# The bias of a neighbourhood attention: loaded as one table, or as 64 tiles from rows stored in DRAM

### What is the reference?

```python
def first_block(x, mem, ...):
    for i in range(DEPTH):                                   # DEPTH = 2
        y = swiglu(x, ffn_w_gate[i, 0], ffn_w_up[i, 0], ffn_w_down[i, 0])
        x = layer_norm(ALPHA * x + 0.5 * y, ...)
        y = mixer_ab(x, ...) if i % 2 == 0 else mixer_c(x, c_w_in[j], c_w_out[j], c_rpb[j])
        x = layer_norm(ALPHA * x + y, ...)
        y = memory_attn(x, mem, ...)
        x = layer_norm(ALPHA * x + y, ...)
        y = swiglu(x, ffn_w_gate[i, 1], ...)
        x = layer_norm(ALPHA * x + 0.5 * y, ...)

def mixer_c(h, w_in, w_out, rpb):                            # rpb: 16 heads x 15 x 31
    rows = S // GRID_W                                       # 4 rows of 64 columns
    kh, kw = min(NA_KH, rows), NA_KW                         # 4 rows, 16 columns are seen
    col_start = jnp.clip(col - kw // 2, 0, GRID_W - kw)
    ...
    def row_block(r):
        dr = rs + jnp.arange(kh) - r                         # row of the key less row of the query
        bias = rpb[:, dr[None, :, None] + NA_KH - 1, dc[:, None, :] + NA_KW - 1]
        s = jnp.einsum('bwhd,bawjhd->bhwaj', q_r, k_nb).astype(jnp.float32) * scale
        s = s + bias.astype(jnp.float32)[None]
        p = jax.nn.softmax(s.reshape(B, C_HEADS, GRID_W, kh * kw), axis=-1)
        ...
```

### Which lines change?

It replaces the copies of the whole table by rows stored per head, and the construction of each head's bias by loads of finished windows that are masked in place.

`store_tables` and its one transfer in ffn00 go. `store_skew(h)` writes, for one head, 7 relative rows x 64 copies of 127 numbers (508 bytes) from `c_rpb` into DRAM; heads 0 to 7 stand ahead of ffn10's gate pieces of chunk 2 and heads 8 to 15 ahead of those of chunk 3. `load_bias(g)` loads four heads' bias in 16 transfers, each of 64 partitions x 4 rows of 64 numbers, into one of two buffers. Groups 0 and 1 stand ahead of ffn10's gate pieces of chunks 4 and 5; groups 2 and 3 stand after the key weights and ahead of the output projection's weights, and wait until VectorE has used the last head of the group two before (heads 3 and 7). GpSimd adds the mask in place for four heads at once, two instructions of 128x1024 for a group, and a head waits for its group's mask. `columns` is now taken with its row tile m, not tile 0.

```diff
-        self.rel = net.part(E, 16, self.REL)
-        self.bias = net.part(E + 16 * self.REL, 4, MT, S)
+        self.bias = net.part(E, 2, MT, 4 * S)
...
-        net.skew = net.nc.dram_tensor("table_copies", (GRID_W, 16 * self.TABLE), F32, kind="Internal").ap()
+        net.skew = net.nc.dram_tensor("bias_rows", (16, 7, GRID_W, self.LINE), F32, kind="Internal").ap()
...
-                self.store_tables()
                 net.issue_before(("ffn00", "gate", 2, 0), since)
             else:
                 self.load_norm(5)
-                self.load_bias()
+                for h in range(8):
+                    self.store_skew(h)
                 net.issue_before(("ffn10", "gate", 2, 0), since)
+                since = len(net.stream)
+                for h in range(8, 16):
+                    self.store_skew(h)
+                net.issue_before(("ffn10", "gate", 3, 0), since)
+                for g in range(2):
+                    since = len(net.stream)
+                    self.load_bias(g)
+                    net.issue_before(("ffn10", "gate", 4 + g, 0), since)
...
                 st["c_k"] = net.plan_proj("c_k", w[:, D:2 * D], blocks(D), KT, split=True)
+                self.load_bias(2)
+                self.load_bias(3)
                 st["mix_out"] = net.plan_proj("c_out", ins["c_w_out"][0], blocks(D), KT)
...
-    TABLE = 15 * 31
-    REL = 5 * 31 + GRID_W
-
-    def store_tables(self):
+    def load_bias(self, g):
...
+        net = self.net
+        after = [("c", "biased", 4 * (g - 1) - 1)] if g >= 2 else []
+        after = after + [("loaded", ("skew", 15))]
+        skew = net.skew
+        for m in range(MT):
+            for r2 in range(2):
+                r = 2 * m + r2
+                for h in range(4):
+                    at = ((4 * g + h) * 7 + 3 - r) * GRID_W * self.LINE + GRID_W - 1
+                    src = bass.AP(skew.tensor, at, [[self.LINE - 1, GRID_W], [GRID_W * self.LINE, 4], [1, GRID_W]])
+                    dst = self.bias[64 * r2:64 * r2 + 64, g % 2, m, h * S:(h + 1) * S]
+                    net.load_param(("bias", g, m, r2, h), dst.rearrange("p (r w) -> p r w", r=4), src, after,
+                                   topic=f"loaded_bias{g % 2}")
+
+    LINE = 2 * GRID_W - 1
+
+    def store_skew(self, h):
...
         rpb = net.ins["c_rpb"]
-        width = 16 * self.TABLE // 15
-        src = bass.AP(rpb.tensor, 0, [[0, GRID_W], [width, 15], [1, width]])
-        dst = bass.AP(net.skew.tensor, 0, [[16 * self.TABLE, GRID_W], [width, 15], [1, width]])
-        net.load_param("table_copies", dst, src)
-
-    def load_bias(self):
...
-        net = self.net
-        for r2 in range(2):
-            src = bass.AP(net.skew.tensor, (5 - r2) * 31 + 15, [[16 * self.TABLE - 1, GRID_W], [self.TABLE, 16], [1, self.REL]])
-            net.load_param(("bias", r2), self.rel[64 * r2:64 * r2 + 64], src, [("loaded", "table_copies"), ("x", 2, 1)],
-                           topic="loaded_bias")
+        src = bass.AP(rpb.tensor, h * 465 + 4 * 31 + 15 - (GRID_W - 1), [[31, 7], [0, GRID_W], [1, self.LINE]])
+        net.load_param(("skew", h), net.skew[h], src, topic="bias_rows_stored")
...
-                bias=self.bias[:, h % 4], need=[("masked", h)]))
+                bias=self.bias[:, h // 4 % 2, :, :].rearrange("p m (h k) -> p m h k", h=4)[:, :, h % 4, :],
+                need=[("masked", h // 4)]))
...
-                pool.wait_ge(*pool.at(("loaded", ("bias", 1))))
-                columns = net.const("columns", MT, S)[:, 0, :].rearrange("p (r w) -> p r w", r=4)
-                for h in range(16):
-                    if h >= 4:
-                        pool.wait_ge(*pool.at(("c", "biased", h - 4)))
+                for g in range(4):
+                    pool.wait_ge(*pool.at(("loaded", ("bias", g, MT - 1, 1, 3))))
                     for m in range(MT):
-                        first = self.rel[:, h, (2 - 2 * m) * 31:(2 - 2 * m) * 31 + GRID_W]
-                        rows = bass.AP(first.tensor, first.offset, [list(first.ap[0]), [31, 4], [1, GRID_W]])
-                        inst = pool.raw.tensor_tensor(self.bias[:, h % 4, m].rearrange("p (r w) -> p r w", r=4), rows, columns, ALU.add)
-                    inst.then_inc(*pool.mark("bias_masked", ("masked", h)))
+                        b = self.bias[:, g % 2, m, :].rearrange("p (h k) -> p h k", h=4)
+                        inst = pool.raw.tensor_tensor(b, b, widen(net.const("columns", MT, S)[:, m, :], 1, 4), ALU.add)
+                    inst.then_inc(*pool.mark("bias_masked", ("masked", g)))
```

### What does the profiler show before the change?

The page is one execution under the profiler, slowest core; times in us unless marked ns, Lnnn a source line. Parts: engine busy times, 40 slices in busy tenths (PEclk is TensorE's granted clock), DMA queues, the critical chain, the costliest instruction groups (busy, mean ns, idle before and its releaser), DMA issues.

```text
span 3413.9 us, 33408 instructions
## 1 busy us (share of the span) xinstructions
PE 3144.5 (92%) x14288; PEld 2355.1 (69%) x14288; DVE 1573.2 (46%) x1875; ACT 1040.8 (30%) x1220; POOL 105.3 (3%) x109
## 2 busy tenths in 40 slices
PE   7996999999999999887898899979897999999999
PEld 5874567878775678544854687537744888888887
DVE  3456135454552354356631543367414544544444
ACT  3433124334441243122001442130102443443343
POOL 0001000000010000000000000000000000000000
PEclk9998999999999999998899999978998999999999
DMA  7541345565524454433023354430041555555554
GB/s 268 175 153 38 136 136 175 179 206 182 166 99 136 136 185 166 141 105 115 1 70 126 114 199 152 149 118 25 14 148 62 174 178 179 186 182 188 185 173 148
DMA packets 226576, 483.82 MB, mean 142 GB/s; under 512 B 11678, under 2 KB 45086, under 8 KB 225982
## 3 DMA queue, kind: packets, MB, share of 16 engines
q1 hardware_dynamic: 226048, 478.03, 41.5%
q10 hardware_dynamic: 380, 3.66, 0.4%
HBM read 476.94 MB, written 2.95 MB: 141 GB/s over the span
## 4 chain that ended last, share of the span: by engine, by line
PE 81%; DVE 10%; DMA 4%; ACT 3%; issue 1%; POOL 1%; SPq 0%; ACTq 0%; DVEq 0%; POOLq 0%
PE psum L352 18%; PE psum L349 17%; PE psum L351 16%; PE psum L350 16%; PE psum L1898 2%; PE psum L1974 2%; PE psum L470 2%; PE psum L1885 2%; PE psum L712 2%; PE psum L687 1%; PE psum L555 1%; DMA weight_ring<-in_moe_wd 1%; PE psum L1871 1%; ACT weight_high_halves L338 1%; PE psum L697 1%
## 5 line engine op out<-in xcount | busy, mean ns | idle before, releaser
L344 DVE TENSOR_TENSOR weight_ring_low_halves<-weight_ring,weight_high_halves 128x2048 fp32r<-128x2048 f32 (+1 forms) x346 | 741.7, 2151 | 887.0 <-ACT weight_high_halves L338 886.9
L349 PE MATMUL psum<-weight_high_halves,stage_area_halves 128*128 128x512 f32 (+2 forms) x2616 | 1009.9, 386 | 38.8 <-DVE stage_area_halves L461 23.2
L351 PE MATMUL psum<-weight_high_halves,stage_area_halves 128*128 128x512 f32 (+2 forms) x2616 | 1000.1, 382 | 0.0
L350 PE MATMUL psum<-weight_ring_low_halves,stage_area_halves 128*128 128x512 f32 (+2 forms) x2616 | 999.6, 382 | 0.0
L338 ACT ACTIVATE weight_high_halves<-weight_ring 128x2048 fp32r<-128x2048 f32 (+1 forms) x346 | 622.7, 1806 | 808.9 <-PE psum L351 387.9
L352 PE MATMUL psum<-weight_ring,stage_area 128*128 128x512 f32 (+2 forms) x1600 | 668.7, 578 | 8.5 <-issue 5.8
L349 PEld LDWEIGHTS psum<-weight_high_halves,stage_area_halves 128*128 128x128 f32 x2616 | 497.9, 190 | 137.1 <-DVE stage_area_halves L461 26.3
L351 PEld LDWEIGHTS psum<-weight_high_halves,stage_area_halves 128*128 128x128 f32 x2616 | 497.3, 190 | 98.6
L350 PEld LDWEIGHTS psum<-weight_ring_low_halves,stage_area_halves 128*128 128x128 f32 x2616 | 497.1, 190 | 92.9
L352 PEld LDWEIGHTS psum<-weight_ring,stage_area 128*128 128x128 f32 x1600 | 303.2, 192 | 359.2 <-issue 354.3
L451 ACT ACTIVATE stage_area<-psum 128x512 f32<-128x512 f32 (+2 forms) x126 | 72.2, 579 | 670.7 <-PE psum L352 371.3
(11 more groups left out here) (244 smaller groups left out, 2262.9 us busy)
## 6 DMA issues: line engine op xcount, KB each, us to landing
weight_ring<-in_ffn_w_down SPq DMA_DIRECT2D x44, 1024.0 KB, 5.0
weight_ring<-in_ffn_w_gate SPq DMA_DIRECT2D x40, 1024.0 KB, 5.2
weight_ring<-in_ffn_w_up SPq DMA_DIRECT2D x40, 1024.0 KB, 5.1
weight_ring<-in_moe_wd SPq DMA_DIRECT2D x40, 1024.0 KB, 5.0
weight_ring<-in_w_in SPq DMA_DIRECT2D x36, 1024.0 KB, 5.0
weight_ring<-in_moe_wg SPq DMA_DIRECT2D x32, 1024.0 KB, 5.2
weight_ring<-in_moe_wu SPq DMA_DIRECT2D x32, 1024.0 KB, 5.2
weight_ring<-in_mem_w_kv SPq DMA_DIRECT2D x16, 1024.0 KB, 5.2
```

Source lines behind the costliest of these rows:

```text
L344: v.raw.tensor_tensor(self.low_half(name), self.in_slot(name), self.high_half(name), ALU.subtract).then_inc(*v.mark("low_halves", ("halves ...
L349: pe.raw.matmul(out, a[1], w[0], start=start, stop=False)
L350: pe.raw.matmul(out, a[0], w[1], start=False, stop=False)
L351: return pe.raw.matmul(out, a[0], w[0], start=False, stop=stop)
```

### How long did it take before?

| | us |
|---|---|
| median of 3 runs | 3410.03 |
| lowest, highest | 3408.98, 3415.73 |
| the profiled execution | 3415.73 |
| its span, first to last instruction | 3413.9 |

### What was predicted before the run?

The matmul engine, busy 92% of the span, bounds the kernel; other work costs only where it makes that engine wait. Terms -6.0 + 56.5 + 0 + 7.4 = 57.9 us on 3410 gave 3468 us, range 3422 to 3512.

### Did it help?

Run time went up by 1.6%.

| | us |
|---|---|
| kernel before, median of 4 runs | 3410.36 (3408.98 to 3415.73) |
| changed kernel, median of 4 runs | 3464.49 (3459.01 to 3471.31) |
| ratio, 95% interval | 1.0156 (1.0133 to 1.0181) |
| the changed kernel's profiled execution, its span | 3465.63, 3463.8 |

The change makes the kernel 54 us slower. The prediction was 58 us. The two profiled spans differ by 49.9 us; before's profiled execution is the slowest of its four.

A forecast was written before the change was run, and what follows sets the result against it.

The forecast's parts named there:

- The copy leaves the first FFN: First FFN, chunk 2: gate weights come 4.8 us sooner, wait 3.6 instead of 8.39 us, half the 2.4 spared; gain 6.0.
- The stores: Second layer's first FFN: two batches of 37.6 us on 7 engines delay gate weights of chunks 2 and 3; +56.5 us.
- The free times of 9.85 and 13.75 us: Second layer's first FFN: queue time the first and second store batch may take at no cost.
- the repeated row: Rival for the stores: reading one row over and over limits a batch to 51 us; +84, 3495 us; chance 0.10.
- The half clock after each batch: Second layer's first FFN: matmul clock halved after each store wait, 2 x 2.4 = 4.8 us.
- Groups 0 and 1: Loads ahead of gate weights of chunks 4 and 5: 13 us a group fits in 13.75 us free, costing nothing.
- The attention: Refilled groups 2 and 3 come late for heads 8 and 12, 6.4 us in all, plus 1 for half clock: +7.4.
- GpSimd's masks otherwise stay at nothing: Masking on GpSimd: 8 instructions do what 32 did, 21 us in all as before, with no further cost.
- All 16 engines sharing the stores: Rival: a store batch takes 16.4 us, waits 6.6 and 2.7 us; +13, 3423 us; chance 0.21.
- Loads by the row: Rival: the bias loads also pay 73 ns a row, 18.8 us a group; 3486 us; chance 0.12.
- Faster: Rival: stores match the weights' 387 GB/s, 4.7 us a batch, unfelt below 9.85; -5, 3405 us; chance 0.08.
- the dearest rival: Stores limited by reading one row over and over, 51 us a batch: +84, 3495 us; chance 0.10.

The follow-up runs named there:

- the second copy: Kernel before with its table copy ahead of the first FFN's chunk 2 issued twice, the second into an unread tensor: 3414.3 us, ratio 1.0014.
- wide_stores: Changed kernel with each store's 64 copies outermost in place of the 7 relative rows: 3428.01 us, ratio 1.0068 against the kernel before.

### Why the prediction came out, point by point

- **The copy leaves the first FFN (-6.0).** Right in kind, 3 us too small: the wait fell by 6.6 us, to 1.78 and not 3.6, and the half clock (2.4) was spared whole; 1.0 us that the execution was late beforehand makes it -8.0 in the ledger. The queue was held up by more than the 4.8 us read between two landings; the second copy's 5.9 us says the same.
- **The stores (+56.5).** Right in mechanism and nearly in size: 35.0 us a batch (31.4 to 35.6 over three executions) where 37.6 stood, twice, at the two places forecast, with the clock at half in each. The free times of 9.85 and 13.75 us hold to about 1.5 us: wait and free time add up to that close to the packets' own length for every batch that made PE wait. That both batches come to 35.0 here is chance. The reason named for 37.6 was only half of it. The prediction multiplied seven engines by the 73 ns of another transfer's rows; in truth a row takes each of seven engines 37 ns when the rows are distinct (18.8 us), and 68 ns as the kernel reads them, one row over and over (35.0). The prediction had the repeated row as a separate rival with a limit of its own whatever the width (51 us); it is neither the limit nor absent, it adds to the width (repetition and where the rows begin taken as one). The term came near because the 73 ns, taken for another reason, happened to have the right size: that is luck.
- **The half clock after each batch (4.8).** It cost 1.6 and 1.2 us (26.7 - 25.1 and 22.4 - 21.2), 2.8 in all.
- **SP itself.** Not foreseen: eight stores hold SP 28.26 us, so that the weights aren't even issued before 759.75. I take it to cost nothing on top, as the queue is served in order anyway; no run parts the two.
- **Groups 0 and 1 (0).** Right: no wait in chunks 4 and 5. SP issues a load in 0.66 us, not 0.49, and 16 take 10.60 us, near the 13 taken.
- **The attention (+7.4 for late groups).** This step failed in its mechanism, and that 7.4 lies near the measured 9.5 is luck: in three other kernels with the same masks and loads it costs 2.4 to 4.0. The GpSimd pair took 4.69 us (5.3 forecast), and group 2 was masked at 1047.31. Head 8 wanted it at 1051.69, or 4.2 us earlier if VectorE hadn't stood: just on time, not 2.9 us late. No VectorE instruction waits for GpSimd at heads 8 and 12, as the prediction wanted to see. What costs there is that VectorE stands while GpSimd's long instructions run. Group 3 was ready at 1065.89; without VectorE's standing (2.16 + 1.98 us) head 12 would have asked at 1062.1 and waited 3.8 us: the lateness is real there, and the standing covers it. "GpSimd's masks otherwise stay at nothing" was the sentence that was wrong: they cost VectorE and so the matmul engine, here (41.0 us for the stage almost without masks, 48.7 to 55.8 with them) and at the layer norm (+2.7). The Trainium skill, page "SBUF — State Buffer", section "Who interferes with whom", says that VectorE in some modes, and with two inputs in SBUF, shares a pair of ports with GpSimd, which one instruction holds to its end while the other is blocked. The trace agrees: 2.46 and 2.42 us beside GpSimd's 2.35, instead of 0.35.
- **The rivals.** All 16 engines sharing the stores is refuted by the windows (0.31 to 0.40), and by the packets (7 a store, 16 in `wide_stores`). `wide_stores` shows what it would have been: +25 us, for which the prediction said +13. Its two batches shift the matmuls by 20.1 us where 11.7 stood (waits of 8.5 and 8.3 instead of 6.6 and 2.7, and half clock after both). Loads by the row: no wait in chunks 4 and 5, so no. Faster: distinct rows spread over all engines come to 13.5 us, so the 9.85 at which it decides isn't reached even then.
- **Small slips in the sums.** Sixteen issues of 0.49 us are 7.8 us, not 7.5; the dearest rival comes to 3494; and the upper bound of 3512 stands for a batch of some 60 us, as one of 55 gives 3503. None of them moves the forecast.

### What carries over to other kernels?

Price a transfer that stands ahead of weights by the slack of its place, and look at its outermost axis first: the same bytes cost 35 or 18.4 us by the order of two axes. Don't build many copies by reading one small row again and again (here its beginning, too, was no multiple of 512 bytes, which no run parts from the repetition), or do it where the queue has room. When work on GpSimd is gathered into longer instructions, check which VectorE instructions run beside them, and in more than one execution: the same long masks cost this attention 2.4 us or 9.5, by where in a head they start.

### What did the hardware show that was not expected?

- 3584 rows of 508 bytes, DRAM to DRAM: 35.0 instead of 18.8 us over seven blocks when each row is read 64 times (in a small table, 124 bytes apart) instead of distinct rows that begin at multiples of 512 bytes, and 18.4 instead of 13.5 us spread out.
- A transfer with 7 outermost has nine packets of 4 bytes fewer than one with 64 or 448 (9919 against 10063 for 16 transfers).
- The share of DMA time goes up to 1.25 in windows with small rows in flight, so a share counts width only against another share.
- Eight such transfers stop the issuing queue for 28.26 us (12.91 when spread out, 9.45 with distinct rows spread out), while 16 loads of 256 rows pass in 10.60.
- A VectorE instruction of 128x2 takes 2.33 us instead of 0.17 beside a GpSimd addition of 128x1024, and nothing in the list of waits names GpSimd for it.
